# A decoder step in float32 halves: one weight unit more converted ahead of the first drain, and two drains halved

**Trace summary.** How to read it: one execution, slowest core, us unless ns; L and a number is a source line. 1 busy time by engine, 2 the same in 40 slices (tenths; PEclk the granted TensorE clock), 3 DMA queues, 4 the chain that set the end, 5 groups by cost and what they waited for, 6 DMA issues and landing times.

```text
span 2272.0 us, 42333 instructions
## 1 busy us (share of the span) xinstructions
PE 2169.7 (95%) x17682; PEld 2088.7 (92%) x17682; DVE 1451.6 (64%) x1717; ACT 939.6 (41%) x1113; POOL 149.3 (7%) x165
## 2 busy tenths in 40 slices
PE   7999999999999979899999999769999999999998
PEld 6999999999999945799999999459999999999998
DVE  5664877656665577476557646666664765687663
ACT  3443454434444334344344434324443444435442
POOL 3000110001001000010010001001000100101000
PEclk9999999999999989899999999989999999999999
DMA  6555445553554443345545554424555454544551
GB/s 206 192 174 178 156 143 185 185 201 125 187 201 140 158 150 112 140 151 183 200 133 187 176 198 151 143 64 134 192 171 181 149 185 171 172 167 150 188 202 48
DMA packets 286443, 370.80 MB, mean 163 GB/s; under 512 B 12303, under 2 KB 212416, under 8 KB 286244
## 3 DMA queue, kind: packets, MB, share of 16 engines
q1 hardware_dynamic: 282682, 365.11, 48.1%
q10 hardware_dynamic: 3626, 3.74, 0.5%
HBM read 364.87 MB, written 8.11 MB: 164 GB/s over the span
## 4 chain that ended last, share of the span: by engine, by line
PE 41%; DVE 11%; issue 10%; ACT 1%; POOL 0%; DVEq 0%; POOLq 0%; ACTq 0%
PE ps L1392 12%; PE ps L1394 12%; PE ps L1393 12%; DVE w_low_ring L866 2%; PE ps L1635 1%; DVE y L1366 1%; DVE x L1372 1%; DVE kt_dec L1185 1%; DVE probs L1133 1%; PE ps L1625 1%; ACT w_high_ring L632 1%; PE ps L1592 1%; DVE y L976 1%; PE ps L1570 0%; PE ps L1414 0%
## 5 line engine op out<-in xcount | busy, mean ns | idle before, releaser
L1392 PE MATMUL ps<-x_hi,w_high_ring 128*128 128x264 f32 x3112 | 889.2, 286 | 9.4 <-DVE w_low_ring L866 9.4
L866 DVE TENSOR_TENSOR w_low_ring<-wstage,w_high_ring 128x2048 fp32r<-128x2048 f32 x332 | 728.5, 2229 | 264.9 <-ACT w_high_ring L632 185.6
L1394 PE MATMUL ps<-x_hi,w_low_ring 128*128 128x264 f32 x3112 | 884.7, 284 | 0.0
L1393 PE MATMUL ps<-x_lo,w_high_ring 128*128 128x264 f32 x3112 | 883.7, 284 | 0.0
L1392 PEld LDWEIGHTS ps<-x_hi,w_high_ring 128*128 128x128 f32 x3112 | 586.4, 188 | 12.2 <-DVE w_low_ring L866 8.4
L1393 PEld LDWEIGHTS ps<-x_lo,w_high_ring 128*128 128x128 f32 x3112 | 587.8, 189 | 0.0
L1394 PEld LDWEIGHTS ps<-x_hi,w_low_ring 128*128 128x128 f32 x3112 | 586.7, 189 | 0.0
L1392 PE MATMUL ps<-h_hi,w_high_ring 128*128 128x264 f32 x1664 | 474.9, 285 | 6.6 <-issue 4.5
L1394 PE MATMUL ps<-h_hi,w_low_ring 128*128 128x264 f32 x1664 | 474.6, 285 | 0.0
L1393 PE MATMUL ps<-h_lo,w_high_ring 128*128 128x264 f32 x1664 | 473.2, 284 | 0.0
L632 ACT ACTIVATE w_high_ring<-wstage 128x2048 fp32r<-128x2048 f32 (+2 forms) x172 | 306.4, 1816 | 295.7 <-PE ps L1394 284.1
(11 more groups left out here) (289 smaller groups left out, 1813.6 us busy)
## 6 DMA issues: line engine op xcount, KB each, us to landing
wstage<-in_ffn_w_in_dram SPq DMA_DIRECT2D x352, 512.0 KB, 4.9
wstage<-in_ffn_w_out_dram SPq DMA_DIRECT2D x160, 512.0 KB, 4.7
wstage<-in_conv_w_in_dram SPq DMA_DIRECT2D x48, 512.0 KB, 4.7
wstage<-in_nsa_w_in_dram SPq DMA_DIRECT2D x20, 512.0 KB, 4.7
wstage<-in_ffn_w_out_dram SPq DMA_DIRECT2D x32, 256.0 KB, 3.5
wstage<-in_conv_w_out_dram SPq DMA_DIRECT2D x16, 512.0 KB, 4.7
wstage<-in_cache_nsa_dram SPq DMA_DIRECT2D x16, 512.0 KB, 4.5
wstage<-in_diff_w_in_dram SPq DMA_DIRECT2D x16, 512.0 KB, 5.5
```

The source lines that it names most:

```text
L866: V.tensor_tensor(w_low_ring[:, u % RING, 0:n, 0:cols], wstage[:, stage_of["w", u] % RING, 0:n, 0:cols], w_high_ring[:, u % RING, 0:n, 0:c ...
L1392: MM(out, wh, hi, start=first, stop=False)
L1393: MM(out, wh, lo, start=False, stop=False)
L1394: return MM(out, wl, hi, start=False, stop=last)
```

**Timings so far.**

- time, median of 3 runs: 2273.84 us
- profiled execution: its own time, its span: 2273.72 us, 2272.0 us
- TensorE matmul busy: 2169.7 us (95%)
- VectorE busy: 1451.6 us (64%)
- ScalarE busy: 939.6 us (41%)
- mean granted TensorE clock: 0.986
- TensorE's idle time ahead of L1392, for w_low_ring of L866: 9.4 us, 19 times, longest 0.8 us
- low part of a weight unit (L866), VectorE: 2229 ns mean, 332 times
- high part of a weight unit (L800), ScalarE: 1900 ns mean, 160 times
- h_lo over two chunks (L903), VectorE: 709 ns mean, 88 times
- h_lo over four chunks (L1026), VectorE: 1259 ns median, 4 times
- loads of a weight unit, 512 KB each part, issue to landing: 4.7 to 4.9 us median

**Computes.**

```python
def half_ffn(x, g_pre, g_post, w_in, w_out):           # 8 times; w_in 1024 x 5632, w_out 2816 x 1024
    gate, up = jnp.split(rms_norm(x, g_pre) @ w_in, 2, axis=-1)
    return x + 0.5 * rms_norm((jax.nn.silu(gate) * up) @ w_out, g_post)

def short_conv(h, buf, w_in, w_conv, w_out):           # layers 0 and 3; w_in 1024 x 3072
    T = h.shape[1]
    c, b, v = jnp.split(h @ w_in, 3, axis=-1)
    u = jnp.concatenate([buf.astype(h.dtype), c * v], axis=1)
    y = w_conv[0] * u[:, 0:T]
    for j in range(1, CONV_W):
        y = y + w_conv[j] * u[:, j:j + T]
    return (b * y) @ w_out, u[:, T:]
```

**Patch.** The plan takes pieces of two chunks instead of four for the convolution's `h`. ScalarE and VectorE each convert one unit more ahead of the first drain of a feed-forward stage; the loops behind take up at the unit that follows. The `conv_b` drain runs over two halves of two chunks.

```diff
-            s.h_piece = {"ffn": 2, "conv": 4, "nsa": 8, "diff": 8}[s.kind]
+            s.h_piece = {"ffn": 2, "conv": 2, "nsa": 8, "diff": 8}[s.kind]
...
                 if s.kind == "ffn":
                     gates0, pieces0 = s.ffn * (NF // 2), s.h_before
-                    split_to(s.ins[0].end + 2)
+                    split_to(s.ins[0].end + 3)
                     ffn_drain(gates0 + 1, pieces0 + 1, slice(0, 2))
                     u0 = split[0]
...
                         if g.kind == "conv_b":
-                            act.wait_ge(h_full, s.h_before + g.n - 3)
-                            nc.scalar.activation(h_hi[:, 4 * (g.n - 4):4 * (g.n - 4) + 4, :], tmp4, ACT.Copy)\
-                                .then_inc(h_high, 1)
+                            for k in range(2):
+                                c = 4 * (g.n - 4) + 2 * k
+                                act.wait_ge(h_full, s.h_before + c // 2 + 1)
+                                nc.scalar.activation(h_hi[:, c:c + 2, :], tmp4[:, 2 * k:2 * k + 2, :], ACT.Copy)\
+                                    .then_inc(h_high, 1)
...
                 elif g.kind == "conv_b":
                     c = 4 * (g.n - 4)
                     if g.n > 4:
-                        dve.wait_ge(h_low, s.h_before + g.n - 4)
-                    V.tensor_tensor(tmp4, gset(g), b3(r_pre[:, :], 4), ALU.mult).then_inc(psum_drained, 1)
-                    dve.wait_ge(psum_drained, g.index + 1)
-                    V.tensor_tensor(tmp4, tmp4, y[:, c:c + 4, :], ALU.mult).then_inc(h_full, 1)
-                    dve.wait_ge(h_high, s.h_before + g.n - 3)
-                    V.tensor_tensor(h_lo[:, c:c + 4, :], tmp4, h_hi[:, c:c + 4, :].bitcast(F32), ALU.subtract)\
-                        .then_inc(h_low, 1)
+                        dve.wait_ge(h_low, s.h_before + c // 2)
+                    for k in range(2):
+                        half, tiles = tmp4[:, 2 * k:2 * k + 2, :], slice(c + 2 * k, c + 2 * k + 2)
+                        scaled = V.tensor_tensor(half, gset(g)[:, 2 * k:2 * k + 2, :], b3(r_pre[:, :], 2), ALU.mult)
+                        if k == 0:
+                            chain(scaled, conv_step)
+                        else:
+                            scaled.then_inc(psum_drained, 1)
+                            dve.wait_ge(psum_drained, g.index + 1)
+                        V.tensor_tensor(half, half, y[:, tiles, :], ALU.mult).then_inc(h_full, 1)
+                    for k in range(2):
+                        half, tiles = tmp4[:, 2 * k:2 * k + 2, :], slice(c + 2 * k, c + 2 * k + 2)
+                        dve.wait_ge(h_high, s.h_before + c // 2 + k + 1)
+                        V.tensor_tensor(h_lo[:, tiles, :], half, h_hi[:, tiles, :].bitcast(F32), ALU.subtract)\
+                            .then_inc(h_low, 1)
...
                 norm_var(pre)
-                split_to(s.ins[0].end + 2)
+                split_to(s.ins[0].end + (3 if s.kind == "ffn" else 2))
                 norm_copy(s)
```

**Predicted.** The prediction took TensorE, busy 95% of the span, as the bound, so only its short stops could be won back: 2273.84 - 8.4 (feed-forward) - 2.1 (convolution) = 2263.3 us, range 2260.5 to 2268.0 us.

**Outcome.** Run time stayed within half a per cent, down by 0.17%.

| | before | after |
|---|---|---|
| median of 22 runs each, taken together | 2274.0 us | 2270.0 us |
| ratio, with its 95% interval | | 0.9983 [0.9976, 0.9989] |
| profiled span | 2272.0 us | 2268.4 us |
| mean granted TensorE clock | 0.986 | 0.986 |
| TensorE idle ahead of L1392/L1402, for the low part of a unit | 9.4 us, 19 times | 2.7 us, 11 times |

What follows compares the result with a forecast made beforehand.

Steps and rivals of the forecast that it cites:

- TensorE's stops ahead of the third input group (8.4 us): Feed-forward stages: eight TensorE stops, one per stage, for the third group's first unit, converted behind the first drain; all 8.4 us go.
- The early conversion fits into VectorE's idle time: Feed-forward, ahead of the first drain: VectorE's early part ends about 991.9, r_pre's copy starts at 992.39; 0.5 us to spare.
- waits for TensorE's broadcast anyway: Feed-forward, first drain: the copy of r_pre waits for TensorE's broadcast and starts at 992.39, so the drain isn't later.
- The first stage: First feed-forward stage: not set apart, one of eight stages with one stop each, 8.4 us together, all to go.
- The convolution (2.1 us): Convolution's first output group: two h_lo stops of 1.1 us go, as halved drains ready the first half after 3.9, not 5.7 us.
- The strongest way to slower: Feed-forward: early unit not ready at 989.6, r_pre late, TensorE waits 2 us per stage; near 2288 us; slower chance 0.03.

**Why the stops went as predicted and the time did not.**

The prediction said 2263.3 us (2260.5 to 2268.0) and gave a gain of over 0.2% a chance of 0.88; measured were 2270.0 us against 2274.0 us before, a ratio of 0.9983 [0.9976, 0.9989], that is 0.17% less, a size to which it had given a chance of 0.09. The main cause of the small gain lies at the start of the eight feed-forward stages. There the change converts one more weight unit, the early unit, ahead of the first drain, and VectorE makes its low part (the pass of L866) ahead of the copy of `r_pre`. This second low part ran while GpSimd computed the reciprocal root of the norm (L616) and stretched that instruction from 2.85 to 5.05 us. TensorE's broadcast of the root had to wait for it, 8.0 us in the eight stages, about what the early unit had won there. With only that low part moved behind the copy of `r_pre`, and all else of the change kept, the kernel took 2261.36 us, a ratio of 0.9941 [0.9928, 0.9955].

**TensorE's stops ahead of the third input group (8.4 us) would go.** They went: TensorE's waits for a unit's low part fell from 9.4 us in 19 to 2.7 us in 11, and its weight loads, which had shown the 8.4 us, no longer wait for one. This step was right.

**The early conversion fits into VectorE's idle time, with 0.5 us to spare, and the first drain isn't later.** Here the prediction failed. For VectorE by itself it was right: the low part ended at 991.52 in the stage looked at, and in a kernel where GpSimd didn't compute the root (nor anything else in its place) the copy came 5.12 us after the variance, as before the change, though both low parts stood ahead of it. What failed is the half sentence that the copy "waits for TensorE's broadcast anyway". The broadcast was taken as a fixed time; it is in turn released by GpSimd, and GpSimd's end moves with VectorE's. The copy came 0.8 us later behind the variance, TensorE stood still for 0.79 us at the broadcast of a stage, and of the 1.05 us that a stage had won 0.3 us were left.

The trace of before had a sign of it: the instruction took 0.85 us after each stage's last group, where VectorE is idle, and 2.85 us before the first drain, where one low part runs, and ended 0.73 us behind that. Had one asked why a 128x3 instruction has two durations, a third could have been estimated for the case that it doesn't get in between two low parts, which these rows leave open: 989.60 + 2.2 + 0.72 = 992.5 us for its end, against a broadcast at 991.82.

The Trainium skill, on the page "SBUF — State Buffer", section "Who interferes with whom", says that a VectorE instruction with two SBUF inputs contends with a GpSimd instruction that reads SBUF, since its second input comes through the interface that the two engines share, and that ScalarE and TensorE have ports of their own. The traces agree that the two engines hold each other up: the low part reads `wstage` and `w_high_ring`, and GpSimd's instruction took 0.85, 2.85 and 5.04 us with none, one and two of them beside it. They agree on ScalarE too: with its three high parts in a row and one low part GpSimd stayed at 2.84 us. That the shared interface is the reason isn't shown here, since no run gave VectorE a pass with one SBUF input in this place.

**The first stage.** The prediction counted it like the other seven, and it lost 2.62 us instead of winning 1.05 us. There VectorE gets to the variance late, behind small work that only this stage has, so the broadcast had no room at all (before the change its weight load waited for GpSimd by 0.2 us already) and TensorE stopped for 2.15 us. Behind the stop the granted clock was 0.70 between 44 and 48 us, that is 1.2 GHz for some 60% of the stretch and 2.4 GHz for the rest, with 25 matmuls in it instead of 36. The rest of the loss, about 1.5 us (2.62 + 1.05 - 2.15), is of the size of these 11 matmuls (1.2 us at 36 in 4 us). With the early unit by itself the same stop came, and the clock fell to 0.81 and 0.76. With the low part moved behind the copy, and with no root on GpSimd, the stop was gone and the clock was 1.00; with the low part moved the stage won 1.09 us.

**The convolution (2.1 us).** The mechanism was right and the term too small: the drains in halves took away both matmul stops of 1.1 us for `h_lo`, and the stages became shorter by 1.46 and 1.44 us, 2.9 us together. From the start of the second drain to the end of the `h_lo` that TensorE needs first it took 4.96 us before and 3.42 us after. The term was read from the matmuls' waits, the 8.4 us from those of the weight loads. The weight loads stood still for 1.6 us ahead of and in a convolution's output group before the change and for 0.2 us after it, 1.4 us less in each of the two stages, which accounts for the difference. By themselves the halved drains gave a ratio of 0.9981 [0.9971, 0.9991], nearly all of the change's gain; the early unit by itself gave 1.0002 [0.9991, 1.0012].

**The strongest way to slower** was that `r_pre` comes late and TensorE waits in every stage. That is what happened, but by another road than the one named (a unit or slot that isn't ready), at another place (the broadcast, not the second group's last tile), and at about 1 us a stage instead of 2. With GpSimd in view it would have been the likeliest case.

What stays open: by their stages the parts of the change sum to 2.4 us, just under the 2.5 to 5.5 us that the times give, and the scatter of whole runs doesn't let the times decide more. That the fall of the clock cost the 1.5 us of the first stage rests on the match in size and on its absence wherever the stop is absent; no run held the stop and kept the clock.

**What to carry to other kernels.**

When work is moved into an engine's idle time, ask not only whether it fits between that engine's own neighbours, but which other engine works in the gap and what it shares with this one. Follow the wait that ends the gap one link further back, here from the copy to the broadcast to GpSimd, and see whether that link's duration depends on the gap being empty: two durations of one instruction in one trace are the sign. Then put the moved work behind the last link of that chain instead of ahead of it; here it was the same pass over a unit, ahead of or behind one copy, and the ratio went from 0.9983 to 0.9941 (each against its own runs of the kernel before).

**What the runs showed of the hardware.**

- GpSimd's TENSOR_TENSOR on 128x3 elements beside VectorE's TENSOR_TENSOR on 128x2048 with two SBUF inputs took 0.85 us with none of them, 2.85 us with one and 5.05 us with two queued one behind the other; it didn't get in between the two, and ended 0.7 us after the last one in the stage looked at. All eight of the third kind took 5.04 or 5.05 us.
- The stops of 0.8 us at the broadcast in seven stages cost about their own length, with a granted clock of 1.00 in the 13 us from each. The stage with the stop of 2.15 us lost some 1.5 us more, with the granted clock at 0.88 and 0.70 in the two stretches of 4 us from 40 us on.
